# Forget bias and causal mask of the attention scores: from VectorE and GpSimd into TensorE's accumulation

## What was changed

Each FoX head's scores are now accumulated in PSUM with three more terms for each query tile: c of the query (8 rows of contraction, a one-hot column of the identity as the moving side, repeated over the keys), -c of the key (the one-hot column as the stationary side), and, on the diagonal block, the causal mask multiplied by the identity. All are f32. VectorE's add-and-maximum becomes a plain maximum out of PSUM, ScalarE's exponential reads PSUM instead of the biased copy and frees the score bank, and GpSimd's write, reads and adds go.

```diff
@@ fox_scores (TensorE)
             def fox_scores(g, hh):
+                if g == 0 and hh == 0:
+                    pe.wait_ge(cst["cst"], 48)
+
+                hd = 4 * g + hh
                 bank = open_at()
                 for t in range(TOK):
                     o = bank[:, t * P:t * P + (t + 1) * P]
-                    last = mm(o, qT[:, hh, t * P:(t + 1) * P], kT[:, hh, 0:(t + 1) * P])
+                    n = (t + 1) * P
+                    mm(o, qT[:, hh, t * P:(t + 1) * P], kT[:, hh, 0:n], True, False)
+                    mm(o, c8[:, 0, t * P:(t + 1) * P], ident[0:8, hd:hd + 1].to_broadcast([8, n]), False, False)
+                    mm(o, ident[0:8, hd:hd + 1].to_broadcast([8, P]), c8[:, 1, 0:n], False, False)
+                    last = mm(bank[:, (2 * t) * P:(2 * t + 1) * P], ident[:, :], mask[:, :], False, True)
                 close_at(last)
@@ fox_steps (TensorE), at half 0
                     turned_qk.clear()
+                    pe.wait_ge(c_ready, 1)
                     fox_scores(g, 0)
@@ softmax_exp (ScalarE)
-                    last = act.activation(pr[:, m % 2, c], (pr[:, m % 2] if causal else at[:, n % 2])[:, c], ACT.Exp,
+                    last = act.activation(pr[:, m % 2, c], at[:, n % 2, c], ACT.Exp,
...
-                last.then_inc(*((sm_exp, 1) if causal else (at_free[n % 2], 1)))
+                last.then_inc(at_free[n % 2], 1)
@@ softmax_max (VectorE)
-                if causal:
-                    if m % 4 == 0:
-                        dve.wait_ge(fb_ready, m // 4 + 1)
-                    for t in range(TOK):
-                        c = slice(t * P, t * P + (t + 1) * P)
-                        last = dve.tensor_tensor_reduce(pr[:, m % 2, c], at[:, n % 2, c], fbias[m // 4][:, m % 4, c],
-                                                        1.0, -3.0e38, ALU.add, ALU.max,
-                                                        smx[:, m % 2, 2, t:t + 1])
-                    last.then_inc(at_free[n % 2], 1)
-                    dve.wait_ge(at_free[n % 2], n // 2 + 1)
-                else:
-                    for t in range(TOK):
-                        c = slice(t * L, (t + 1) * L)
-                        last = dve.tensor_reduce(smx[:, m % 2, 2, t:t + 1], at[:, n % 2, c], AX.X, ALU.max)
-                    link(last)
+                for t in range(TOK):
+                    c = slice(t * P, t * P + (t + 1) * P) if causal else slice(t * L, (t + 1) * L)
+                    last = dve.tensor_reduce(smx[:, m % 2, 2, t:t + 1], at[:, n % 2, c], AX.X, ALU.max)
+                link(last)
@@ softmax_norm (VectorE)
-                dve.wait_ge(*((sm_exp, m + 1) if causal else (at_free[n % 2], n // 2 + 1)))
+                dve.wait_ge(at_free[n % 2], n // 2 + 1)
@@ GpSimd
-                if g == 0:
-                    pool.wait_ge(c_ready, 1)
-                    pool.dma_start(c_d, c8[:, 1, :]).then_inc(c_out, 16)
-                    pool.wait_ge(c_out, 16)
-
-            def fox_bias(g):
-
-                c3 = c_d[4 * g:4 * g + 4, :].unsqueeze(0)
-                pool.dma_start(fbias[g][:, :, 0:P], c3[:, :, 0:P].to_broadcast([P, 4, P])).then_inc(c_in[g], 16)
-                pool.dma_start(fbias[g][:, :, P:P + L], c3.to_broadcast([P, 4, L])).then_inc(c_in[g], 16)
-                pool.wait_ge(cst["cst"], 48)
-                pool.wait_ge(c_in[g], 32)
-                for c in (0, L):
-                    v = fbias[g][:, :, c:c + P]
-                    last = pool.tensor_tensor(v, v, mask[:, :].unsqueeze(1).to_broadcast([P, 4, P]), ALU.add)
-                last.then_inc(fb_ready, 1)
-
-            fox_bias(0)
-            wait_block(4 + 9)
-            fox_bias(1)
```

More of the change, by code:

```diff
@@ L183, in trunk @@
         dec = view(10240, 768, "p (h n) -> p h n", h=2)
-        fbias = [view(at_, 4 * 384, "p (h n) -> p h n", h=4) for at_ in (1024, 6144)]
         stat = sb("stat", [P, 8, 6])
@@ L238, in trunk @@
         t_d = nc.dram_tensor("t_d", [P, G, GW], F32, kind="Internal").ap()
-        c_d = nc.dram_tensor("c_d", [8, L], F32, kind="Internal").ap()
         y_d = nc.dram_tensor("y_d", [L, G * GC], F32, kind="Internal").ap()
@@ L269, in trunk @@
         c_ready = sem("c_ready")
-        c_out, c_in, fb_ready = sem("c_out"), [sem(f"c_in{g}") for g in range(2)], sem("fb_ready")
-        sm_exp = sem("sm_exp")
         t_out = sem("t_out")
```

## What the kernel has to compute

```python
def fox_attention(q, k, v, f_logit):
    b, h, l, d = q.shape
    nq = l // Q_BLOCK
    c = jnp.cumsum(jax.nn.log_sigmoid(f_logit.astype(F32)), axis=1).transpose(0, 2, 1)
...
    def block(args):
        qi, ci, i = args
        s = jnp.einsum('bhqd,bhkd->bhqk', qi, k, preferred_element_type=F32) * scale
        s = s + ci[..., None] - c[:, :, None, :]
        qpos = i * Q_BLOCK + jnp.arange(Q_BLOCK)
        s = jnp.where(qpos[:, None] >= kpos[None, :], s, -jnp.inf)
        p = jax.nn.softmax(s, axis=-1)
        return jnp.einsum('bhqk,bhkd->bhqd', p.astype(v.dtype), v)
```

## Where the time went without the edit

| | before |
|---|---|
| median of 3 runs | 2518.35 us (2517.97 to 2518.94) |
| profiled execution | 2518.35 us, span 2516.3 us |
| TensorE (PE) busy | 2442.2 us, 97% |
| VectorE (DVE) busy | 1445.8 us, 57% |
| ScalarE (ACT) busy | 1171.3 us, 47% |
| GpSimd (POOL) busy | 308.3 us, 12% |
| granted TensorE clock, mean | 0.993 of full speed |
| chain that ended last | PE 86%, DVE 8%, DMA 3%, ACT 1%, issue 1% |

### Its profile

The page is one execution under the profiler, slowest core; times in us unless marked ns, Lnnn a source line. Parts: engine busy times, 40 slices in busy tenths (PEclk is TensorE's granted clock), DMA queues, the critical chain, the costliest instruction groups (busy, mean ns, idle before and its releaser), DMA issues.

```text
span 2516.3 us, 30882 instructions
## 1 busy us (share of the span) xinstructions
PE 2442.2 (97%) x11945; PEld 2017.0 (80%) x11945; DVE 1445.8 (57%) x1699; ACT 1171.3 (47%) x1565; POOL 308.3 (12%) x439
## 2 busy tenths in 40 slices
PE   8999999999999999989999997999999999999997
PEld 7888887788888888867788875788888888888886
DVE  5546554556555555688755547466655555555555
ACT  6544444456443444433445443556644444444444
POOL 0033120100484000055400100000000000000000
PEclk9999999999999999999999999999999999999999
DMA  8655564554556556555675766865555565565563
GB/s 292 208 168 191 177 210 158 162 189 146 184 185 196 187 183 197 187 183 186 219 246 181 213 217 178 264 220 167 171 190 191 185 193 190 184 195 187 183 192 109
DMA packets 261787, 482.16 MB, mean 192 GB/s; under 512 B 18388, under 2 KB 42516, under 8 KB 261556
## 3 DMA queue, kind: packets, MB, share of 16 engines
q1 hardware_dynamic: 242548, 453.35, 55.7%
q0 software_dynamic: 4448, 15.40, 2.0%
q10 hardware_dynamic: 14688, 12.00, 1.5%
HBM read 464.51 MB, written 20.39 MB: 193 GB/s over the span
## 4 chain that ended last, share of the span: by engine, by line
PE 86%; DVE 8%; DMA 3%; ACT 1%; issue 1%; SPq 0%; ACTq 0%; DVEq 0%
PE acc L535 27%; PE acc L537 26%; PE acc L536 26%; PE tp L564 3%; DVE wlo L1595 2%; PE at L588 1%; DMA ca_d<-arena 1%; DMA kvk<-ca_d 1%; PE tp L588 1%; PE acc L826 1%; PE acc L824 1%; PE acc L825 1%; ACT whi L1070 0%; DVE h L1629 0%; DVE arena L1683 0%
## 5 line engine op out<-in xcount | busy, mean ns | idle before, releaser
L1595 DVE TENSOR_TENSOR wlo<-raw,whi 128x1024 fp32r<-128x1024 f32 x824 | 1036.0, 1263 | 909.8 <-ACT whi L1070 907.8
L1070 ACT ACTIVATE whi<-raw 128x1024 fp32r<-128x1024 f32 x824 | 871.1, 1061 | 1043.6 <-PE acc L537 1024.3
L535 PE MATMUL acc<-whi,xt_hi 128*128 128x512 f32 x1760 | 696.9, 396 | 16.0 <-DVE wlo L1595 13.5
L537 PE MATMUL acc<-whi,xt_lo 128*128 128x512 f32 x1760 | 687.1, 390 | 0.0
L536 PE MATMUL acc<-wlo,xt_hi 128*128 128x512 f32 x1760 | 686.5, 390 | 0.0
L535 PE MATMUL acc<-whi,yt_hi 128*128 128x512 f32 x1472 | 581.4, 395 | 11.5 <-DVE yt_lo L1748 4.2
L537 PE MATMUL acc<-whi,yt_lo 128*128 128x512 f32 x1472 | 575.3, 391 | 0.0
L536 PE MATMUL acc<-wlo,yt_hi 128*128 128x512 f32 x1472 | 575.0, 391 | 0.0
L535 PEld LDWEIGHTS acc<-whi,xt_hi 128*128 128x128 f32 x1760 | 331.0, 188 | 93.3 <-DVE wlo L1595 15.0
L537 PEld LDWEIGHTS acc<-whi,xt_lo 128*128 128x128 f32 x1760 | 331.0, 188 | 70.4
L536 PEld LDWEIGHTS acc<-wlo,xt_hi 128*128 128x128 f32 x1760 | 331.2, 188 | 66.2
(11 more groups left out here) (202 smaller groups left out, 1138.0 us busy)
## 6 DMA issues: line engine op xcount, KB each, us to landing
raw<-in_mlp_w SPq DMA_DIRECT2D x256, 1024.0 KB, 5.3
raw<-in_ab_w_in SPq DMA_DIRECT2D x56, 1024.0 KB, 5.1
raw<-in_cd_w_in SPq DMA_DIRECT2D x32, 1024.0 KB, 5.5
raw<-in_xa_wkv SPq DMA_DIRECT2D x16, 1024.0 KB, 7.3
raw<-in_ab_w_out SPq DMA_DIRECT2D x16, 1024.0 KB, 5.1
raw<-in_cd_w_out SPq DMA_DIRECT2D x16, 1024.0 KB, 5.8
raw<-in_xa_wq SPq DMA_DIRECT2D x8, 1024.0 KB, 5.1
ca_d<-arena ACTq DMA_DIRECT2D x16, 288.0 KB, 2.5
```

The source lines that it names most:

```text
L535: pe.matmul(a, xh, whi[:, w, kk], start=opens and kk == 0, stop=False)
L537: last = pe.matmul(a, xl, whi[:, w, kk], start=False, stop=closes and kk == 1)
L1070: act.activation(split_weights(whi, kind, i), half_weights(raw, kind, i), ACT.Copy)\
L1595: dve.tensor_tensor(split_weights(wlo, kind, i), half_weights(raw, kind, i), split_weights(whi, kind, i).bitcast(F32), ALU.subtract).then_ ...
```

## Expected

TensorE was taken to bound the kernel where the change acts. Added columns less absorbed waits, 14.0 - 1.9 - 0.6 = 11.5 us, were rounded to 11 for a shorter softmax chain: 2529.4 us, range 2525 to 2534.

## Timing with the edit

Change in run time: +0.91%.

| | before | after |
|---|---|---|
| median | 2518.26 us (2517.97 to 2518.94) | 2541.47 us (2539.82 to 2542.04) |
| profiled execution, span | 2516.3 us | 2539.6 us |
| PE busy | 2442.2 us | 2468.6 us |
| POOL busy | 308.3 us | 296.8 us |

The ratio is 1.0091, 95% interval 1.0079 to 1.0103: the kernel became 23.2 us slower. That is twice the loss of 11 us that was predicted, and outside the range of 2525 to 2534 us.

A forecast was written before the change was run, and what follows sets the result against it.

The forecast's parts named there:

- TensorE bounds the stage: At the heads, TensorE is busy in nearly all of 370 to 480 us, with only 5.3 us of waits on VectorE.
- Freeing VectorE and GpSimd: VectorE's pass keeps its shapes and GpSimd's transfers end nowhere on the path: nothing gained for either.
- 1.75 us a head for the added columns: On TensorE, 1,024 added columns a head at 1.71 ns each, 14.0 us over eight heads.
- Eight rows cost what 128 cost: In the added bias matmuls, eight contraction rows were assumed to stream no faster than 128; no further cost was named.
- Waits that absorb part: TensorE's waits on VectorE around the heads take up part of the 14.0 us: 1.9 and 0.6 us over both groups.
- 1.9 us of waits before the first turned head: Two heads' added work (3.5 us) fills TensorE's wait for the normalised row; 1.9 us disappears over both groups.
- the wait ahead of the last turn: The later 0.65 us wait grows as the 1.07 us one goes, so only some 0.3 us a group stays saved.
- the tenths from a shorter softmax chain: A slightly shorter softmax chain may give back some tenths, taking the loss from 11.5 to 11 us.
- The named other side: Added matmuls stream in half the time, 7.0 us, and all 5.3 us of waits fill: 2520 us; within 0.2% 0.06, faster 0.02.

## Looking back

### Why the prediction was wrong

**The main cause.** The kernel became 23.2 us slower, where 11 us were predicted, because TensorE, the engine that sets the end, got six more f32 matmuls for each head, and because four of the six contract over only 8 rows. With the same matmuls padded to 128 rows the kernel took 2529.84 us instead of 2541.47 us; with none of them it took 2516.78 us, against 2518.26 us before. The split is read from a mark behind the heads, the start of the one transpose of the state-space rows on TensorE: 640.2 us before and 663.6 us in the changed kernel, 23.4 us later. The kernel with 128 rows reaches it at 650.6 us. With 8 rows, but a piece of projection put between the two heads that follow each other, so that the clock stays up, it comes at 656.6 us:

| part | us | from |
|---|---|---|
| added columns, less what fills waits | 10.4 | 650.6 (128 rows) - 640.2 (before) |
| gaps where the row count changes, weight loads among them | 6.0 | 656.6 (8 rows, clock stands) - 650.6 |
| clock at 1.2 GHz from the second of two heads in a row | 7.0 | 663.6 (changed kernel) - 656.6 |

Each mark is one profiled execution. Counted from the start of the first head instead (377.63, 377.26, 376.98 and 377.82 us), the parts are 10.8, 6.2 and 6.2 us, so each is known to about 1 us.

**TensorE bounds the stage: right.** The prediction took the added matmuls to lie on the path. Without them, and with the rest of the change in place, the time was that of before (ratio 0.9996, 0.9987 to 1.0006). Freeing VectorE and GpSimd moved the mark by 1.0 us, half of it already there when the first head began.

**1.75 us a head for the added columns: right for 128 rows.** The figure came from 1.71 ns a column, measured on scores over 128 rows. With the bias matmuls padded to 128 rows a head took 2.41 us against 0.65 us, 1.76 us more (the six added matmuls stream 1,024 columns). That kernel's 2529.84 us lie within 0.5 us of the 2529.4 predicted for the changed kernel: the sum is one for matmuls that all have 128 rows.

**Eight rows cost what 128 cost: wrong; this is the step that failed.** The prediction said only that eight rows "stream no faster", and took the columns as the whole price of the added matmuls, 14.0 us; whatever else the 8 rows might cost stood at nothing, without a reason. It was 13.0 of the 23.4 us: 6.0 around the changes of the row count, told here, and 7.0 by the clock, told below. The columns do stream alike: two 8-row matmuls in a row, 128 columns each, still start 0.22 us apart once the row count has settled (378.52 and 378.74 us with those matmuls grouped). But around them the head took 3.18 us instead of 2.41. At each of the four changes between 128 and 8 rows a head loses 0.2 us. The weight-load rows (PEld) of the changed kernel show what is different there. The load of the first bias matmul behind the scores (378.13 us) begins where its own matmul does and not under the matmul ahead of it, and likewise at the mask (378.77 us). Between the two 8-row matmuls it begins 0.11 us ahead of its own (378.35 and 378.46 us):

```profile
378.13 0.29 PEld L584 LDWEIGHTS at<-ident,c 8*128 8x128 f32 x2
378.13 0.48 PE L584 MATMUL at<-ident,c 8*128 8x128 f32 x2
378.35 0.30 PEld L584 LDWEIGHTS at<-c,ident 8*128 8x128 f32 x2
378.46 0.38 PE L584 MATMUL at<-c,ident 8*128 8x128 f32 x2
378.77 0.30 PEld L584 LDWEIGHTS at<-mask,ident 128*128 128x128 f32 x2
378.77 0.49 PE L584 MATMUL at<-mask,ident 128*128 128x128 f32 x2
```

With two changes a head instead of four it took 2.80 us, so the cost goes with the changes, 8 x 0.77 = 6.2 us in all. That the late load makes all of the gap isn't shown. The Trainium skill (TensorE: Matmul & The Clock Gate, Part 2, "Step-by-step: what each phase is for") says that weight loads are pulled ahead of running matmuls when their row groups don't conflict or when they go to the background weight buffer. The trace agrees that the pull-ahead is there between equal row counts (the load at 378.35 us) and shows it missing where the count changes (378.13 and 378.77 us).

**The clock: not foreseen.** The prediction had no term for it; the granted clock stood at 1.00 all through the stage before. In the changed kernel it fell to 0.50, that is 1.2 GHz, 5.5 us into the first two heads in a row (mixed 8- and 128-row matmuls, 6.4 us at the full clock), at about 383.3 us, and stayed there until 390.1 us. The twelve 512-column matmuls of the next half then started 0.43 us apart instead of 0.23:

```profile
386.22 0.63 PE L531 MATMUL acc<-whi,xt_hi 128*128 128x512 f32 x1
...
386.64 0.63 PE L532 MATMUL acc<-wlo,xt_hi 128*128 128x512 f32 x1
```

With 1.4 us of projection matmuls put between the two heads the clock stood, and the mark came 7.0 us earlier (2536.41 against 2541.47 us by the medians). A stretch of 7.5 us of short f32 matmuls over 128 rows left it at 1.00. With the four 8-row matmuls of a head put next to each other, and so two changes of the row count a head, the kernel took 2533.96 us. With its 8-row columns doubled, without more changes, it took 2557.93 us. The streaming of 768 more columns a head is only some 10 us of these 24 (8 x 768 x 1.71 ns). The clock was then at 0.50 for 27 us in all, behind one single head of each group too, and half of that, some 13.6 us, is lost. So in these kernels the clock falls for much 8-row work in a short time, and not for the zeros, for the length of the stretch or for the pauses alone. Whether the pauses add to it isn't shown. The evidence is one profiled execution of each kernel.

The same page of the Trainium skill (Part 1, "What's actually happening") says that the gate follows how busy TensorE has recently been. By the profile's busy share the trace doesn't agree: it was 1.00 in the microsecond before the clock fell and in that in which it fell.

**Waits that absorb part: right in the main.** The prediction let 1.9 us of waits before the first turned head vanish and the wait ahead of the last turn grow from 0.65 us. Measured, the first kind is gone and the last grew to 1.6 us a group. TensorE's waits from 370 to 500 us went from 5.3 to 3.1 us, 2.2 us less where the prediction had 2.5, and 3 with the tenths from a shorter softmax chain. With 128 rows, 8 x 1.76 = 14.1 us of added work came out as 10.4 us at the mark, 10.8 us counted from the first head, so 3.3 to 3.7 us were absorbed. Where the 1 us or so beyond the waits lies isn't shown.

**The named other side was the wrong one.** The strongest rival had the added matmuls at half their price. The open question about 8 rows was whether they cost more.

**Open.** With the 8-row matmuls grouped, the profiled execution kept its clock at 1.00 although its 8-row columns are those of the changed kernel. Its two heads in a row lasted 5.6 us, hardly longer than the 5.3 and 5.5 us after which the clock fell in the two groups of the changed kernel. It isn't settled what makes the difference there, nor whether the clock fell in the executions of that kernel that took 5 to 8 us longer.

### What to carry to other kernels

Price a small matmul on the bounding engine by its columns only if its contraction has as many rows as its neighbours'. If it hasn't, pad the operands with zeros to the same rows, which costs no column time (here 2529.84 against 2541.47 us), or at least put the small ones together (2533.96 us). Even padded the change lost 11 us: a bias moved into an engine that is 97% busy has to be cheaper there than the waits it fills, and taking this work from VectorE and GpSimd gave about 1 us.

### What the runs showed of the hardware that was not expected

- A change between 128 and 8 rows of contraction, either way, opened a gap of about 0.2 us, in part the weight load, between matmuls that otherwise follow without one.
- The granted clock fell to 0.50 while TensorE's busy share was 1.00, in a stretch of mixed 8- and 128-row f32 matmuls. It came back in 128-row work, 6.8 us later in the changed kernel, and 3.4 us later behind a single head with its 8-row columns doubled. 128-row matmuls of the same columns, and 7.5 us of them in a row, left it at 1.00.
- A one-hot column repeated by a stride of zero, as the stationary or the moving side, streams like any other operand (over 128 rows 0.22 us for 128 f32 columns, 0.43 us for 256).
